# Four projections of the mixer as pairs of 64-column matmuls

## The chip, the cores and the metric

The kernel runs on one core of a Trainium2 chip. The metric is device time in microseconds, from the launch to the end of the last instruction; lower is better. Before the change the median of three runs is 1047.87 us (1047.5 to 1049.43).

## The reference

One step of a small streaming encoder with one layer. A prompt of 16 meta tokens and 1024 tokens, and a sample of 64 tokens, go through a mixer and then through a mixture of experts; all values are fp32 and D is 1024.

```python
xn = rmsnorm(x, norm_mix)
u, q, k, v, r, z = split(xn @ w_in)               # 512, 256, 256, 512, 512 and 16 columns
pool_y = pool_mix(u, prefix, w_pool) * pool_scale  # windows of 2, 4, 8 and 16 tokens
log_a = log_sigmoid(z @ w_gate_up + b_gate) / 16
o, s_new = gla_chunked(q / 8, k, v, log_a, s0)     # 4 heads, chunks of 64 tokens
o = rmsnorm_head(o) * gla_norm * silu(r)
h = x + concat(pool_y, o) @ w_out
h = h + hier_moe(rmsnorm(h))                       # best group of 4, then 2 of its 8 experts
y = rmsnorm(h) * norm_final
```

An expert is `(silu(x @ w_eg) * (x @ w_eu)) @ w_ed`, with 512 inner columns.

## The kernel before

It is written engine by engine: each of the five engines has its own program, and semaphores tie them together. The order of the work on TensorE is the order in which its program is written; no scheduler moves anything.

The tokens form 9 tiles of 128. The first half of the program, the mixer, goes through `body(i)` once for each tile: tiles 0 and 1 are written out, tiles 2 to 7 are one hardware loop, tile 8 is written out again. The second half goes through the 32 experts, two to an iteration of a loop.

On TensorE `body(i)` runs in this order: `proj_z`, the z projection, in four strips of 32 columns (L1404); `proj_qk_gate`, which projects q and k in four blocks of 128 features and puts, after the first block, the head means of the tile before (`head_means`, L1512) and the gate's two products (L1422); `ranks(i - 2)`, two short bf16 products for the routing of an earlier tile (L1558, L1559); `proj_u`, four blocks; `mark(i - 2)`, two short products with 96 columns of weights (L1564); `proj_r`, four blocks; `project_out(i - 1)`, 16 products with 512 moving columns (L1515); `pool_mix` (L1453), `proj_v` (L1446), transposes (L1375), and the attention's small products (L1474 to L1506). `ranks` and `mark` are there from tile 2 on. Tile 0 has neither them nor `head_means` nor `project_out`; it has four transposes of the pooling history (`turn_history`, L1375) between `proj_u` and `proj_r`, and `proj_v` follows `proj_r`.

The q, k, u and r projections all go through the helper `features` (L1394): for each of the 8 slices `k` of D it loads a block of 128x128 weights from `w_in_sb` and streams the 128 tokens of `xnT` through it, adding up in a part of a PSUM bank. That is 12 blocks of features, 96 products, for each tile. The weights of `w_in` stay in SBUF, in the tensor `arena`, for all tiles; when the last tile has read them, the first experts' weights are loaded over them.

The experts' first products (`up`, L1693) are written with two strips of 64 columns, their second (`down`, L1705 and L1712) with strips of 32.

Of the kernel before, what the change touches and what calls it, by code (L numbers as in the profile page):

```python
# [28 lines left out]
P = 128  # L29
D = 1024  # L30
KD = D // P
SEQ = 1024
SAMPLE = 64
CHUNK = 64
# [17 lines left out]
U0, Q0, K0, V0, R0, Z0 = (0, D_POOL, D_POOL + D_QK, D_POOL + 2 * D_QK, D_POOL + 2 * D_QK + D_V, D_POOL + 2 * D_QK + 2 * D_V)  # L52
# [135 lines left out]
def build(nc, x_all, state_pool, state_gla, norm_mix, w_in, w_gate_up, b_gate, w_pool, pool_scale, gla_norm, w_out,  # L188
# [5 lines left out]
    with ExitStack() as ctx:  # L194
        def sb(name, shape, dt=F32):
            return ctx.enter_context(nc.sbuf_tensor(name, shape, dt))
# [4 lines left out]
        bank = [ctx.enter_context(nc.psum_tensor(f"bank{n}", [P, 512], F32)) for n in range(8)]  # L201
# [8 lines left out]
        w_in_sb = arena[:, 0:KD * D_IN].rearrange("p (k n) -> p k n", k=KD)  # L210
# [36 lines left out]
        xnT = sb("xnT", [P, KD, P])  # L247
# [1123 lines left out]
        def _(pe):  # L1371
            mm = nc.tensor.matmul

            def turn(out, src, n):
                return nc.tensor.transpose(out, src, ident[0:n, 0:n])  # L1375
# [12 lines left out]
                        last = turn(bank[half][:, k * P:(k + 1) * P], xs[:, 4 * half + k, :], P)  # L1388
                    last.then_inc(s["pe_xT"], 1)

            def features(out, a, b):

                for k in range(KD):
                    last = mm(out, w_in_sb[:, k, a:b], xnT[:, k, :], start=k == 0, stop=k == KD - 1)  # L1394
                return last

            def proj_z(i, first=False):
# [10 lines left out]
            def proj_qk_gate(i, first=False):  # L1408
                if first:
                    pe.wait_ge(s["w_qk_in"], 16)  # L1410
                else:
                    pe.wait_ge(s["sA_ready"], i)
                for m in range(2 * PAIRS):
                    last = features(bank[2][:, m * P:(m + 1) * P], Q0 + m * P, Q0 + (m + 1) * P)
                    if m == 0:
                        if not first:
                            head_means(i - 1)
                        if first:
                            pe.wait_ge(s["gate_small_in"], 16 * GATE_SMALL)
                        pe.wait_ge(s["z_ready"], i + 1)  # L1420
                        for g in range(PAIRS):
                            gate = mm(bank[3][:, (1 + g) * P:(2 + g) * P], w_up_sb[:, g * P:(g + 1) * P], z_sb[:, :], start=True, stop=True)  # L1422
                        gate.then_inc(s["pe_gate"], 1)
                last.then_inc(s["pe_qk"], 1)

            def proj_u(i, first=False):
                if first:
                    pe.wait_ge(s["w_u_in"], 16)
                else:
                    pe.wait_ge(s["mixo_ready"], i)  # L1430
                for m in range(NG):
                    last = features(bank[4][:, m * P:(m + 1) * P], U0 + m * P, U0 + (m + 1) * P)
                last.then_inc(s["pe_u"], 1)

            def proj_r(i, first=False):
                if first:
                    pe.wait_ge(s["w_r_in"], 16)
                for m in range(HEADS):
                    last = features(bank[5][:, m * P:(m + 1) * P], R0 + m * P, R0 + (m + 1) * P)
                last.then_inc(s["pe_r"], 1)  # L1440

            def proj_v(i, a, b, first=False):
# [67 lines left out]
            def head_means(j):  # L1510
                pe.wait_ge(s["osq_ready"], 2 * j + 2)
                mm(bank[5][:, :], one_dv[:, :], osq[:, :, :].rearrange("p h n -> p (h n)"), start=True, stop=True).then_inc(s["pe_ones"], 1)  # L1512
# [59 lines left out]
            def body(i, first=False, second=False, last=False):  # L1572
                ranking = not (first or second)
                proj_z(i, first)
                proj_qk_gate(i, first)
                if ranking:
                    ranks(i - 2)
                proj_u(i, first)
                if first:
                    pe.wait_ge(s["state_small_in"], 16 * STATE_SMALL)  # L1580
                    turn_history()
                if ranking:
                    mark(i - 2)
                proj_r(i, first)
                if not (first or last):
                    project_out(i - 1)
# [60 lines left out]
            for n in range(2):  # L1647
                for g in range(NG):
                    last = turn(bank[4 + 2 * n][0:HIST, g * P:(g + 1) * P], u_keep[:, n, g, :], P)
# [14 lines left out]
            for half in range(2):  # L1664
                for k in range(4):
                    last = mm(first_bank[half][:, k * BLOCK:(k + 1) * BLOCK], hs[:, 4 * half + k, :], first_sel, start=False, stop=True,
                              skip_group_check=True)
# [91 lines left out]
            with pe.If(n_x > 0):  # L1759
                with pe.Fori(0, EXTRA) as n:  # L1760
                    with pe.If(n < n_x):
                        pe.wait_ge(s["x_rows"], 16 * n + 16)
                        for half in range(2):
                            for k in range(4):
                                c = (4 * half + k) * P
                                last = turn(bank[half][:, k * BLOCK:(k + 1) * BLOCK], rows[0][:, c:c + P], BLOCK)
# [63 lines left out]
```

## Time and profile before

| | us |
|---|---|
| median of 3 runs | 1047.87 |
| lowest and highest | 1047.5, 1049.43 |
| profiled execution, first to last instruction (its span) | 1045.4 |
| TensorE busy with matmuls | 1016.8 |
| TensorE busy with weight loads | 809.1 |
| VectorE, ScalarE, GpSimd busy | 403.5, 243.8, 105.6 |

The page gives no other time of the profiled execution than its span, 1045.4 us. The median of the runs is 2.5 us above it, which is what lies around the instructions.

[...]

### The profile page before, as it was taken

What the parts mean: (1) busy time and instruction counts of PE and PEld (TensorE: products, weight loads), DVE (VectorE), ACT (ScalarE), POOL (GpSimd) and SP (SyncE); (2) the same over time, 40 slices, a digit from 0 to 9 for tenths busy, and PEclk for the clock granted to TensorE, in tenths of its full rate; (3) what the DMA queues carried; (4) which work ended last, traced back from release to release, by engine and by line L of the source; (5) the groups of instructions that cost most, each with busy time, mean ns of one, the idle gap of its engine ahead of it and who ended that gap; (6) DMA issues with size and microseconds to landing.
All of it is one profiled execution on the core that took longest, in us unless ns stands there. A gap on an engine that the chain in (4) does not pass through costs nothing.

```text
span 1045.4 us, 33263 instructions
## 1 busy us (share of the span) xinstructions
PE 1016.8 (97%) x14818; PEld 809.1 (77%) x14818; DVE 403.5 (39%) x911; ACT 243.8 (23%) x531; POOL 105.6 (10%) x171
## 2 busy tenths in 40 slices
PE   8999999999999999999999999999999999999977
PEld 7786868686867677748888898888888888988843
DVE  2333534444444444427532332332322323323237
ACT  2352332323232322121111111111111111111125
POOL 0110101010101010101111011111110110111000
PEclk9999999999999999999999999999999999999989
DMA  9911010000000001084999999999999999999949
GB/s 331 350 57 41 1 41 0 40 0 40 0 40 0 40 0 40 29 334 177 413 417 425 418 424 419 419 423 417 423 418 417 424 415 426 416 415 423 382 184 392
DMA packets 54292, 263.23 MB, mean 252 GB/s; under 512 B 11368, under 2 KB 13992, under 8 KB 46026
## 3 DMA queue, kind: packets, MB, share of 16 engines
q1 hardware_dynamic: 43466, 235.12, 55.2%
q0 software_dynamic: 8192, 18.06, 4.5%
q10 hardware_dynamic: 2592, 9.44, 2.2%
q8 instruction: 32, 0.52, 0.2%
q14 instruction: 10, 0.08, 0.0%
HBM read 247.11 MB, written 27.19 MB: 262 GB/s over the span
## 4 chain that ended last, share of the span: by engine, by line
PE 85%; DMA 11%; DVE 1%; issue 1%; ACT 1%; SPq 0%; DVEq 0%; ACTq 0%
PE bank L1693 23%; PE bank L1394 19%; PE bank L1515 11%; DMA arena<-in_w_ed 10%; PE bank L1705 9%; PE bank L1446 6%; PE bank L1712 5%; PE bank L1375 3%; PE bank L1495 1%; DMA arena<-in_w_in 1%; PE bank L1776 1%; PE bank L1453 1%; PE bank L1512 1%; PE bank L1785 1%; PE bank L1784 1%
## 5 line engine op out<-in xcount | busy, mean ns | idle before, releaser
L1394 PE MATMUL bank<-xnT,arena 128*128 128x128 f32 x1728 | 201.0, 277 | 3.3 <-DMA arena<-in_w_in 1.9
L1394 PEld LDWEIGHTS bank<-xnT,arena 128*128 128x128 f32 x1728 | 196.8, 193 | 5.7 <-DVE sA L943 3.5
L1693 PEld LDWEIGHTS bank<-xnT,arena 128*64 128x64 f32 x4096 | 156.4, 137 | 8.2 <-issue 7.0
L1693 PEld LDWEIGHTS bank<-hnT,arena 128*64 128x64 f32 x4096 | 156.3, 137 | 7.3 <-issue 7.3
L1693 PE MATMUL bank<-xnT,arena 128*64 128x88 f32 x4096 | 159.5, 239 | 1.6 <-issue 1.6
L1693 PE MATMUL bank<-hnT,arena 128*64 128x88 f32 x4096 | 159.3, 239 | 0.4 <-issue 0.4
L1210 DVE TENSOR_SCALAR mixT<-mixT 128x352 f32<-128x352 f32 x32 | 14.2, 445 | 308.1 <-ACT mixT L797 308.1
L1515 PE MATMUL bank<-arena,mixT 128*128 128x512 f32 x256 | 111.7, 593 | 0.0
L1515 PEld LDWEIGHTS bank<-arena,mixT 128*128 128x128 f32 x256 | 47.9, 190 | 57.2 <-issue 57.1
L1705 PE MATMUL bank<-arena,osq 128*32 128x384 f32 (+1 forms) x768 | 85.7, 487 | 2.6 <-DMA arena<-in_w_ed 2.6
L1705 PE MATMUL bank<-arena,silu_r 128*32 128x384 f32 (+1 forms) x768 | 85.7, 487 | 0.6 <-DMA arena<-in_w_ed 0.5
L1712 PE MATMUL bank<-arena,silu_r 128*32 128x256 f32 (+1 forms) x384 | 86.1, 380 | 0.0
L1712 PE MATMUL bank<-arena,osq 128*32 128x256 f32 (+1 forms) x384 | 85.9, 380 | 0.0
L1211 DVE RECIPROCAL mixT<-mixT 128x352 f32<-128x352 f32 x32 | 75.3, 2353 | 1.1
L1446 PE MATMUL bank<-arena,xnT 128*128 128x512 f32 x144 | 64.8, 592 | 0.0
L802 ACT ACTIVATE kz_v<-bank 88x384 f32<-88x384 f32 x32 | 13.8, 482 | 171.6 <-PE bank L1712 171.6
L1712 PEld LDWEIGHTS bank<-arena,silu_r 128*32 128x32 f32 (+1 forms) x384 | 40.0, 107 | 17.4 <-issue 0.5
L1712 PEld LDWEIGHTS bank<-arena,osq 128*32 128x32 f32 (+1 forms) x384 | 40.0, 107 | 16.2
L802 ACT ACTIVATE hs<-bank 88x384 f32<-88x384 f32 x31 | 13.5, 482 | 167.5 <-PE bank L1712 167.5
L529 POOL TENSOR_TENSOR window_work<-window_work 128x568 f32<-128x568 f32 x9 | 10.2, 1132 | 397.5 <-ACT window_work L670 397.5
L1446 PEld LDWEIGHTS bank<-arena,xnT 128*128 128x128 f32 x144 | 26.0, 190 | 25.8 <-issue 25.8
L1705 PEld LDWEIGHTS bank<-arena,osq 128*32 128x32 f32 (+1 forms) x768 | 28.6, 107 | 12.8 <-issue 2.6
(259 smaller groups left out, 993.1 us busy)
## 6 DMA issues: line engine op xcount, KB each, us to landing
arena<-in_w_eg SPq DMA_DIRECT2D x32, 2048.0 KB, 21.5
arena<-in_w_eu SPq DMA_DIRECT2D x32, 2048.0 KB, 22.9
arena<-in_w_ed SPq DMA_DIRECT2D x32, 2048.0 KB, 21.8
hn_rows<-hs ACTq DMA_DIRECT2D x18, 512.0 KB, 3.4
arena<-pick_rows SPq DMA_DIRECT2D x18, 512.0 KB, 10.3
arena<-in_w_in SPq DMA_DIRECT2D x3, 2048.0 KB, 11.8
arena<-in_w_out SPq DMA_DIRECT2D x1, 4096.0 KB, 13.3
out_y_prompt<-arena SPq DMA_DIRECT2D x8, 512.0 KB, 5.9
```

Source lines behind the costliest of these rows:

```text
L802: A(ye[b][0:BLOCK, half * OWN:(half + 1) * OWN], bank[6 + half][0:BLOCK, 0:OWN], ACT.Copy).then_inc(s["ye_ready"], 1)
L1210: moe.then(V.tensor_scalar(gs[:, 0:NH], sig[:, 0:NH], 1.0, None, ALU.add))
L1211: moe.then(V.reciprocal(gs[:, 0:NH], gs[:, 0:NH]))
L1375: return nc.tensor.transpose(out, src, ident[0:n, 0:n])
L1394: last = mm(out, w_in_sb[:, k, a:b], xnT[:, k, :], start=k == 0, stop=k == KD - 1)
L1446: last = mm(bank[6][:, :], xnT[:, k, :], w_in_sb[:, k, V0:R0], start=k == 0, stop=k == KD - 1)
L1453: last = mm(bank[4][:, g * P:(g + 1) * P], w_pool_sb[:, g, :], pooled[:, g, :], start=True, stop=True)
L1495: mm(o_of(r)[:, p, :], v_sb[:, h * DV:(h + 1) * DV], sc[:, h, :], start=p == 0, stop=False, skip_group_check=True)
L1515: return mm(out[:, :], mix[:, k, :], w_out_sb[:, k, n * 512:(n + 1) * 512], start=k == 0, stop=k == KD - 1)
L1693: last = mm(out[q * SW:(q + 1) * SW, n * BLOCK:(n + 1) * BLOCK], w[:, k, m * P + q * SW:m * P + (q + 1) * SW], rowsT[b][:, k, :], start=k ...
L1705: last = mm(bank[6 + half][a:z, 0:OWN], tokens(k, g), wd[b][:, k, half * OWN:(half + 1) * OWN], start=k == 0, stop=k == KF - 1)
L1712: return mm(bank[n][STORE:STORE + z - a, c:c + REST], tokens(k, g), wd[b][:, k, 2 * OWN:D], start=k == 0 and c == 0, stop=k == KF - 1, ski ...
```

## The change

`features` takes the number of a bank and of a block and issues two products where it issued one: one with the first 64 columns of the weights, whose result goes to partitions 0 to 63 of the bank, and one with the other 64, to partitions 64 to 127. `xnT` is streamed by both. The calls of `proj_qk_gate`, `proj_u` and `proj_r` are adapted; everything else stands as it was.

```diff
-            def features(out, a, b):
+            def features(n, m, a):
 
                 for k in range(KD):
-                    last = mm(out, w_in_sb[:, k, a:b], xnT[:, k, :], start=k == 0, stop=k == KD - 1)
+                    for q in range(2):
+                        last = mm(bank[n][q * CHUNK:(q + 1) * CHUNK, m * P:(m + 1) * P], w_in_sb[:, k, a + q * CHUNK:a + (q + 1) * CHUNK],
+                                  xnT[:, k, :], start=k == 0, stop=k == KD - 1)
                 return last
...
-                    last = features(bank[2][:, m * P:(m + 1) * P], Q0 + m * P, Q0 + (m + 1) * P)
+                    last = features(2, m, Q0 + m * P)
...
-                    last = features(bank[4][:, m * P:(m + 1) * P], U0 + m * P, U0 + (m + 1) * P)
+                    last = features(4, m, U0 + m * P)
...
-                    last = features(bank[5][:, m * P:(m + 1) * P], R0 + m * P, R0 + (m + 1) * P)
+                    last = features(5, m, R0 + m * P)
```

The order of the work stays; lines behind `features` stand two further down. TensorE, in the loop over tiles 2 to 7, from the z projection to the output projection. A row is a line, what is written and read, the partitions and columns of the result, and the count of products. Before:

```order
L1404 MATMUL bank<-xnT,arena 32x128 x8
L1394 MATMUL bank<-xnT,arena 128x128 x8
L1511 ISA
L1512 MATMUL bank<-osq,one_dv 128x512
L1420 REGISTER_ALU
L1422 MATMUL bank<-z_sb,w_up_sb 128x128 x2
L1394 MATMUL bank<-xnT,arena 128x128 x24
L1558 MATMUL bank<-M_bf,before_bf 128x32
L1559 MATMUL bank<-M_bf,ones_bf 128x32
L1394 MATMUL bank<-xnT,arena 128x128 x32
L1564 MATMUL bank<-M_tok,at_rank 96x32 x2
L1394 MATMUL bank<-xnT,arena 128x128 x32
```

The same place in the changed kernel:

```order
L1406 MATMUL bank<-xnT,arena 32x128 x8
L1395 MATMUL bank<-xnT,arena 64x128 x16
L1513 ISA
L1514 MATMUL bank<-osq,one_dv 128x512
L1422 REGISTER_ALU
L1424 MATMUL bank<-z_sb,w_up_sb 128x128 x2
L1395 MATMUL bank<-xnT,arena 64x128 x48
L1560 MATMUL bank<-M_bf,before_bf 128x32
L1561 MATMUL bank<-M_bf,ones_bf 128x32
L1395 MATMUL bank<-xnT,arena 64x128 x64
L1566 MATMUL bank<-M_tok,at_rank 96x32 x2
L1395 MATMUL bank<-xnT,arena 64x128 x64
```

Nothing has moved, but the rows of `features` count twice as many products with 64 result partitions each, and the rows between them have 128 or 96.

TensorE again, tile 0, from the z projection to the v projection. Before:

```order
L1404 MATMUL bank<-xnT,arena 32x128 x8
L1394 MATMUL bank<-xnT,arena 128x128 x8
L1422 MATMUL bank<-z_sb,w_up_sb 128x128 x2
L1394 MATMUL bank<-xnT,arena 128x128 x56
L1375 MATMUL bank<-cst,osq 128x15 x4
L1394 MATMUL bank<-xnT,arena 128x128 x32
L1446 MATMUL bank<-arena,xnT 128x512 x6
```

After:

```order
L1406 MATMUL bank<-xnT,arena 32x128 x8
L1395 MATMUL bank<-xnT,arena 64x128 x16
L1424 MATMUL bank<-z_sb,w_up_sb 128x128 x2
L1395 MATMUL bank<-xnT,arena 64x128 x112
L1375 MATMUL bank<-cst,osq 128x15 x4
L1395 MATMUL bank<-xnT,arena 64x128 x64
L1448 MATMUL bank<-arena,xnT 128x512 x6
```

Here too only the number and width of the products of `features` differ.

## Rows read from the trace of the kernel before

**Rows 1.** The page: span, busy time of TensorE, granted clock in 40 slices.

```profile
span 1045.4 us, 33263 instructions
...
PE 1016.8 (97%) x14818; PEld 809.1 (77%) x14818; DVE 403.5 (39%) x911; ACT 243.8 (23%) x531; POOL 105.6 (10%) x171
...
PEclk9999999999999999999999999999999999999989
```

**Rows 2.** Waits of TensorE: total us, times, longest us.

```profile
PE bank L1394 <- DMA arena<-in_w_in: 1.9, 1, 1.9
PE bank L1394 <- DVE sA L943: 1.4, 7, 0.2
```

**Rows 3.** Stretches: us, busy PE, PEld, DVE, ACT, POOL, PEclk, DMA share, GB/s.

```profile
285.00:330.00 45.00, 44.62 (x416) 35.03 (x415) 18.66 (x66) 14.65 (x29) 3.12 (x4) 1.00 0.06 23
...
480.00:1000.00 520.00, 514.84 (x10787) 445.01 (x10788) 172.53 (x276) 77.22 (x190) 72.91 (x122) 1.00 0.99 408
```

**Rows 4.** Groups: partitions*columns of weights, moving shape, count, busy us, mean ns.

```profile
L1394 PE MATMUL bank<-xnT,arena 128*128 128x128 f32 x1728 | 201.0, 277 | 3.3 <-DMA arena<-in_w_in 1.9
L1394 PEld LDWEIGHTS bank<-xnT,arena 128*128 128x128 f32 x1728 | 196.8, 193 | 5.7 <-DVE sA L943 3.5
```

**Rows 5.** Timeline of PE, tile 6 and on: start us, length us, work, count.

```profile
301.76 0.38 PE L1375 MATMUL bank<-cst,k_dec 128*128 128x128 f32 x2
302.07 0.46 PE L1474 MATMUL bank<-q_wide,k_i 64*64 64x64 f32 x16
...
304.07 1.16 PE L1495 MATMUL bank<-sc,kz_v 128*128 128x128 f32 x8
...
305.81 0.64 PE L1404 MATMUL bank<-xnT,arena 128*32 128x128 f32 x16
306.67 2.05 PE L1394 MATMUL bank<-xnT,arena 128*128 128x128 f32 x16 [0.21 <-DVE sA L943]
...
309.42 0.61 PE L1422 MATMUL bank<-z_sb,w_up_sb 128*128 128x128 f32 x4
309.86 5.52 PE L1394 MATMUL bank<-xnT,arena 128*128 128x128 f32 x48
315.22 0.18 PE L1558 MATMUL bank<-M_bf,before_bf 128*128 128x32 bf16 x1
...
315.28 7.39 PE L1394 MATMUL bank<-xnT,arena 128*128 128x128 f32 x64
322.50 0.45 PE L1564 MATMUL bank<-M_tok,at_rank 128*96 128x32 f32 x4
322.79 7.39 PE L1394 MATMUL bank<-xnT,arena 128*128 128x128 f32 x64
...
358.16 2.05 PE L1394 MATMUL bank<-xnT,arena 128*128 128x128 f32 x16 [0.21 <-DVE sA L943]
```

**Rows 6.** Timelines of 578.4 to 578.8 and 584.2 to 584.9, two experts.

```profile
578.16 0.55 PE L1693 MATMUL bank<-hnT,arena 128*64 128x88 f32 x10
...
578.64 0.37 PE L1375 MATMUL bank<-cst,window_work 88*128 88x88 f32 x2
...
584.41 0.38 PE L1712 MATMUL bank<-arena,silu_r 128*24 128x256 f32 x1
...
584.72 0.37 PE L1693 MATMUL bank<-xnT,arena 128*64 128x88 f32 x4
```

**Rows 7.** Timeline of 306.18 to 307: the last rounds of a z projection.

```profile
305.94 0.52 PE L1404 MATMUL bank<-xnT,arena 128*32 128x128 f32 x12
```

**Rows 8.** Tile 0: timeline of PE, and a stretch as in rows 3.

```profile
14.48 1.06 PE L1422 MATMUL bank<-z_sb,w_up_sb 128*128 128x128 f32 x4
...
28.97 7.41 PE L1394 MATMUL bank<-xnT,arena 128*128 128x128 f32 x64
...
13.40:16.70 3.30, 3.30 (x18) 3.30 (x17) 1.19 (x5) 0.00 (x0) 0.00 (x0) 0.50 1.05 398
```

**Rows 9.** Waits of TensorE over the whole run, as in rows 2.

```profile
PE bank L1693 <- issue: 1.9, 3, 1.1
```

## The prediction, as it was put on record before the changed kernel ran

> **What bounds the kernel now.** I read the page first: TensorE is busy for 1016.8 of 1045.4 us and its clock is full nearly everywhere [rows 1]. So what counts is how closely its instructions follow one another. The table by stretches says the same of the mixer and of the experts: 44.6 of 45 us in a stretch of a little under one tile, 514.8 of 520 us with the experts, where the DMA engines are also at 0.99 of their time [rows 3]. Third the waits: in the mixer TensorE waits 1.9 us once for weights of tile 0, and 1.4 us in seven pieces of at most 0.2 us for VectorE's `sA`, always ahead of the q projection [rows 2]. No other wait stands between `features` and the work around it, so a time added to or taken from TensorE there moves the end one for one. The experts follow rigidly: their first weights can be loaded only when tile 8 has read `w_in`, which shifts with the mixer, and TensorE starts on them later by the same amount.
>
> The line that changes has 1728 records (864 products) and 201.0 us [rows 4], about 23 us in each tile.
>
> **The gain inside a block.** From rows 5, the 64 records of the u projection last 7.39 us; less the last one's 0.275 and a first distance of 0.19 there are 62 distances in 6.92 us, 111.7 ns each. I look for what sets them. The weight loads of this line are busy 196.8 us for 1728 records, 114 ns each [rows 4]: a load of 128 columns takes as long as the stream of 128 tokens, and the next matmul follows its end. With narrower weights the load drops out. In the z projection, four strips of 32 columns, each with 128 moving columns, 12 records last 0.52 us; less 0.273 and the small offsets of the strips (0.027) that is 0.22 us for two rounds, 109 to 110 ns a round of four [rows 7]. The experts' pairs of 64 columns come at (0.55 - 0.239 - 0.007) / 4 = 76 ns for 88 moving columns [rows 6]; from 88 to 128 columns 40 more at 0.833 ns (the slope between the 76 ns and the 109 of rows 7) give 109.3. Both say that strips lie beside each other, and that a pair takes 109.3 ns where one record took 111.7. Gain: 2.4 ns for each of 1728 records less those next to a border and those at half clock, about 1700: **4.1 us**. It can't be much more, since 128 moving columns took 109 in every form of the trace, and it is at least nothing.
>
> **The cost at the borders.** Every place where the width of the weights in use changes shows a hole. Into narrow: the last transpose of `k_dec` starts at 301.76 + 0.11 = 301.87, the 64x64 products at 302.07, 0.20 later, where 0.11 is the distance without a change [rows 5]. With the experts the last 256-column record starts at 584.41 and the first pair at 584.72: 0.31, which is 0.21 of streaming and again 0.09 to 0.10 [rows 6]. Behind it the first distance is 0.37 - 0.239 - 0.007 = 0.125 where 0.076 is usual, since the first half load has nothing to lie under: 0.05 more. Into wide: last pair at 578.16 + 0.31 = 578.47, the transposes at 578.64, 0.17 for a stream of 0.073: again 0.10 [rows 6]. Then the wide load is exposed, and it costs more: the eight records at 304.07 last 1.16 us, 0.885 between the first and last start, where seven distances of 0.112 make 0.78: 0.10 more; the same at 306.67 (sixteen records, 2.05 us) [rows 5]. A border thus costs 0.14 us into 64 columns (0.25 against 0.11) and 0.20 us into 128 (0.31 with the second strip's offset, against 0.11). The change of 96 to 128 columns of weights costs none: of the four records at 322.50 (0.45 us, 0.25 the last) the last starts 0.20 in, two of its distances being 85 ns, and 322.79 is again 85 ns later [rows 5], so `mark` counts as wide.
>
> [...]
>
> Now the new borders of one tile from 2 to 8, by the order of the work:
> - Head means and gate, between the first and second block: one into wide and one into narrow, 0.20 + 0.14 = +0.345 us.
> - `ranks`: before, from the last record ahead (0.11 before 315.22) to 315.28 and the longer first distance behind (0.19 for 0.11) it takes 0.245 us [rows 5]. After: 0.21 to the first load, two bf16 loads and short streams of about 0.03 each, a drain of 0.12, a half load of 0.05: 0.435. +0.19.
> - `mark`: before 0.396 + 0.08 = 0.475; after 0.21 + a load of 0.083 + three distances of 0.085 + 0.12 + 0.05 = 0.72. +0.245.
> - r to the output projection (v in tile 8), into wide: +0.205.
> - z to q: this border was there, but the load behind it is now half as long, and behind the wait for `sA`: -0.06.
>
> Sum +0.925 us a tile, for seven tiles 6.5 us. Tile 1 has only the first, fourth and fifth: +0.49. [...] At half clock I put the excursion at 0.40 to 0.75 us and take 0.58; the transposes of the history (15 rows) were a border before, since the 64 records behind them last 7.41 us with a first distance of 0.21 [rows 8], so there the change gives 0.06 back; z to q gives 0.08 back; the border into `proj_v` costs 0.20. Together +0.64.
>
> Borders 6.5 + 0.49 + 0.64 = **7.6 us**, gain 4.1 us, balance **+3.5 us**. The bounds: if only the drains count, 55 new borders at 0.095 are 5.2 us and the balance +1.1; if each costs as the dearest one (0.20), 11 us and +7. I stay with 7.6, since each of its terms has a row of the same kind.
>
> What of this lies beside other work? The waits for `sA` end before the first block and the new holes come after it, so they hide none. VectorE and ScalarE get q, k, u and r 0.2 to 0.9 us later, but are wanted only after the output and v projections, some 20 us on. Instructions: a pair issues twice as many as a block did, one matmul or load each 27 ns; the experts do it each 19 ns (38 per record of both) with no hole inside a loop.
>
> Span 1045.4 + 3.5 = 1048.9 us, and with the 2.5 us around it **1051.4 us** against the median of 1047.87.
>
> **The rivals.**
> 1. *Code runs short.* The experts written out ahead of the loop have three gaps of 1.9 us in all that nothing else explains [rows 9]; twice the instructions in tiles 0, 1 and 8 and in the loop's first pass could bring such gaps to the mixer. For it: DMA is near its limit in tile 0 [rows 8] as with the experts. Against: tile 0 has no such gap now, its only wait being for weights [rows 2]. At 0.6 us a gap, two to six gaps: 1053 to 1055.
> 2. *The drain alone.* If the exposed loads come out hidden, only 5.2 us stand against 4.1: 1049.0 us, not to be told from before.
> 3. *The borders are about rows, not columns.* Some holes of the trace change the rows of the weights too (64x64). Were that what costs, only the gain would be left: 1047.9 - 4.1 = 1043.8 us, faster. It decides from where the new borders cost under 0.075 us each. Against: in rows 6 the change is in columns alone and costs 0.14.
> [...]
>
> [...]
>
> **How the numbers follow.** My forecast 0.71 (own range 1050.0 to 1053.0), rival 1 0.11, rival 2 0.11, rival 3 0.05, rival 4 0.02. About 0.2%, 2.1 us, is what a measurement can tell from no change, so slower begins at 1050.0. Of my forecast 0.64 lies above that and 0.07 within, since its terms may be off by 1 us and the runs spread by 1.9. Slower 0.64 + 0.11 + 0.02 = 0.77; within 0.07 + 0.11 = 0.18; faster 0.05. The range reaches from rival 2 to the upper end of rival 1: 1048.6 to 1055.0.
>
> **What would show it.** In the changed profile pairs 109 ns apart; 0.20 us from the last pair to the head means, the ranks' first product, `mark` and the output projection, with a long first distance behind; a tile from 2 to 7 longer by 0.925 less 0.46, so 51.95 us where it was 51.49 (the q blocks of tiles 6 and 7 start at 306.67 and 358.16 [rows 5]); the experts' stretch as long as before. I am wrong if the pairs stay at 112 (then 1055.5), if the holes are absent, or if the experts give the shift back.

## The result, and the profile after

The changed kernel takes 1052.43 us (median of 7 runs, 1050.12 to 1054.09) against 1048.70 us for the kernel before in its 7 runs. The ratio is 1.0032, with a 95% interval of 1.0019 to 1.0046. The forecast was 1051.4 us against the 1047.87 known then, a ratio of 1.0034. In a second series of 11 runs the ratio was 1.0027 (1.0017 to 1.0037). The change makes the kernel slower by about 3 us (3.4 by the first ratio, 2.8 by the second): a third of a percent, small but clear of the spread.

The page after, where it answers to [rows 1, 4]; PE is TensorE's matmuls, PEld its weight loads, and a group gives the weights' partitions and columns, the count, the busy us and the mean ns:

```profile
span 1052.2 us, 36719 instructions
...
PE 1020.6 (97%) x16546; PEld 805.2 (77%) x16546; DVE 402.4 (38%) x911; ACT 244.0 (23%) x531; POOL 105.9 (10%) x171
...
L1395 PE MATMUL bank<-xnT,arena 128*64 128x128 f32 x3456 | 198.2, 275 | 3.9 <-DMA arena<-in_w_in 2.5
L1395 PEld LDWEIGHTS bank<-xnT,arena 128*64 128x64 f32 x3456 | 190.1, 138 | 8.1 <-DVE sA L943 3.6
```

The line of `features` has twice the records (an fp32 product stands as two of them: 864 products and 1728 records before, 1728 and 3456 now) and is busy for 198.2 us where it was 201.0 [rows 4]. Read alone this group says that the change works. TensorE as a whole is nevertheless busy 3.8 us longer. The holes at the borders count as busy time, since they lie under records that still run: a record lasts 275 ns, a border 200. Another part of the 3.8 us is a longer stay at half clock in this profile's tile 0, which has nothing to do with the change (see the last experiment). A reader who goes by busy time sees neither the holes nor the cause; only the distances between starts show them. The records of a stream overlap: the 3456 of `features`, 275 ns each, make 950 us, and the line is busy for 198.2. So in a merged row of equal instructions the distance is the row's length, less the length of one, divided by the count less one.

The timeline of TensorE in tile 6, for [rows 5]: start, length, line, work, count.

```profile
310.44 1.97 PE L1395 MATMUL bank<-xnT,arena 128*64 128x128 f32 x32 [0.21 <-DVE sA L943]
312.34 1.12 PE L1514 MATMUL bank<-osq,one_dv 128*128 128x512 f32 x2
313.30 0.61 PE L1424 MATMUL bank<-z_sb,w_up_sb 128*128 128x128 f32 x4
313.84 5.46 PE L1395 MATMUL bank<-xnT,arena 128*64 128x128 f32 x96
319.23 0.19 PE L1560 MATMUL bank<-M_bf,before_bf 128*128 128x32 bf16 x1
319.27 0.18 PE L1561 MATMUL bank<-M_bf,ones_bf 128*128 128x32 bf16 x1
319.38 7.21 PE L1395 MATMUL bank<-xnT,arena 128*64 128x128 f32 x128
326.52 0.53 PE L1566 MATMUL bank<-M_tok,at_rank 128*96 128x32 f32 x4
326.97 7.21 PE L1395 MATMUL bank<-xnT,arena 128*64 128x128 f32 x128
334.11 11.43 PE L1517 MATMUL bank<-arena,mixT 128*128 128x512 f32 x26
```

Inside a block: the 128 records of u last 7.21 us. Less one record (0.272), the second strip's offset (0.007) and a first distance of 0.153 there are 62 distances in 6.78 us, 109.3 ns a pair where a whole record took 111.7. At the borders: the last record ahead of the head means starts at 310.44 + 1.97 - 0.272 = 312.14, the head means at 312.34, 0.20 later; their second record follows 1.12 - 0.592 = 0.53 behind the first where it was 0.43, the exposed load. The last record of r starts at 326.97 + 7.21 - 0.272 = 333.91 and the output projection at 334.11, again 0.20, with the same 0.53 to its second record. Into narrow: the gate's last record starts at 313.30 + 0.61 - 0.275 = 313.635 and the pairs at 313.84, 0.205 later. The weight loads show what lies behind a border: `one_dv` begins to load at 312.34 us, together with its own first product, where the kernel before began at 308.45, 0.11 us ahead of the product at 308.56.

From that q block to the next tile's is 51.92 us, where it was 51.49.

### The profile page after: what moved, and what is told of

Same layout as the page of the kernel before. It is cut to its first block, busy times and chain, and to the rows that moved or that the text cites. A ratio compares the mean times of both kernels' runs of the same rounds, so it can differ in the third digit from the quotient of the medians.

```text
span 1052.2 us, 36719 instructions
## 1 busy us (share of the span) xinstructions
PE 1020.6 (97%) x16546; PEld 805.2 (77%) x16546; DVE 402.4 (38%) x911; ACT 244.0 (23%) x531; POOL 105.9 (10%) x171
## 4 chain that ended last, share of the span: by engine, by line
PE 85%; DMA 11%; DVE 1%; issue 1%; ACT 1%; SPq 0%; DVEq 0%; ACTq 0%
PE bank L1695 23%; PE bank L1395 19%; PE bank L1517 11%; DMA arena<-in_w_ed 10%; PE bank L1707 9%; PE bank L1448 6%; PE bank L1714 5%; PE bank L1375 3%; PE bank L1497 1%; DMA arena<-in_w_in 1%; PE bank L1514 1%; PE bank L1778 1%; PE bank L1455 1%; PE bank L1785 1%; PE bank L1787 1%
## 5 line engine op out<-in xcount | busy, mean ns | idle before, releaser
L1395 PE MATMUL bank<-xnT,arena 128*64 128x128 f32 x3456 | 198.2, 275 | 3.9 <-DMA arena<-in_w_in 2.5
L1395 PEld LDWEIGHTS bank<-xnT,arena 128*64 128x64 f32 x3456 | 190.1, 138 | 8.1 <-DVE sA L943 3.6
L1695 PEld LDWEIGHTS bank<-xnT,arena 128*64 128x64 f32 x4096 | 156.6, 137 | 9.9 <-issue 8.1
L1714 PEld LDWEIGHTS bank<-arena,osq 128*32 128x32 f32 (+1 forms) x384 | 40.0, 107 | 16.2
L529 POOL TENSOR_TENSOR window_work<-window_work 128x568 f32<-128x568 f32 x9 | 10.2, 1135 | 402.2 <-ACT window_work L670 402.2
L797 ACT ACTIVATE mixT<-bank 128x352 f32<-128x352 f32 x32 | 14.9, 464 | 101.2 <-PE bank L1695 101.2
```

The lines of the kernel that those rows point to most:

```text
L797: A(sig[:, 0:NH], bank[2 + b][:, 0:NH], ACT.Exp, scale=-1.0).then_inc(s["sig_ready"], 1)
L1395: last = mm(bank[n][q * CHUNK:(q + 1) * CHUNK, m * P:(m + 1) * P], w_in_sb[:, k, a + q * CHUNK:a + (q + 1) * CHUNK], xnT[:, k, :], start=k ...
L1695: last = mm(out[q * SW:(q + 1) * SW, n * BLOCK:(n + 1) * BLOCK], w[:, k, m * P + q * SW:m * P + (q + 1) * SW], rowsT[b][:, k, :], start=k ...
L1714: return mm(bank[n][STORE:STORE + z - a, c:c + REST], tokens(k, g), wd[b][:, k, 2 * OWN:D], start=k == 0 and c == 0, stop=k == KF - 1, ski ...
```

## The experiments

To compare stretches, each profile was cut at the starts of the z projections. In us, with the kernels of the experiments below; "half clock" is the time in tile 0 with the granted clock at 0.50:

| kernel | tile 0 | half clock in it | tile 1 | tile 5 | tile 6 | tile 7 | tile 8 to the experts | experts, first to last | rest |
|---|---|---|---|---|---|---|---|---|---|
| before | 39.41 | 3.41 | 50.98 | 51.50 | 51.49 | 51.46 | 77.30 | 500.19 | 59.15 |
| before, again | 41.24 | 6.83 | 50.98 | 51.49 | 51.55 | 51.41 | 77.32 | 500.04 | 59.25 |
| changed | 41.12 | 6.83 | 50.99 | 51.91 | 51.91 | 51.89 | 77.72 | 501.19 | 59.87 |
| changed, again | 37.80 | 0 | 51.00 | 51.90 | 51.92 | 51.89 | 77.73 | 500.57 | 59.81 |
| `alt` | 40.38 | 3.41 | 52.20 | 52.69 | 52.70 | 52.66 | 78.50 | 500.46 | 59.29 |
| `all64` | 39.00 | 0 | 50.64 | 50.94 | 51.00 | 50.92 | 77.58 | 501.22 | 59.70 |
| `all64_pv32` | 39.32 | 3.41 | 50.56 | 50.99 | 50.82 | 50.88 | 77.50 | 500.73 | 59.37 |
| `ur32` | 43.88 | 3.41 | 51.13 | 56.47 | 56.53 | 53.20 | 77.75 | 500.01 | 60.98 |
| `four32` | 49.38 | 3.41 | 50.97 | 59.55 | 58.58 | 53.55 | 77.67 | 500.81 | 59.05 |

Tiles 1 and 5 to 8 repeat to 0.06 us; tile 0, the experts and the rest don't.

**`alt`: many borders, a third of the gain.**

```diff
+                split = n in (4, 5) and m % 2 == 1
                 for k in range(KD):
...
-                    for q in range(2):
-                        last = mm(bank[n][q * CHUNK:(q + 1) * CHUNK, m * P:(m + 1) * P], w_in_sb[:, k, a + q * CHUNK:a + (q + 1) * CHUNK],
+                    for q in range(2 if split else 1):
+                        w = CHUNK if split else P
+                        last = mm(bank[n][q * w:(q + 1) * w, m * P:(m + 1) * P], w_in_sb[:, k, a + q * w:a + (q + 1) * w],
```

> Against the kernel before, only every second block of u and r (blocks 1 and 3) runs as pairs of 64 columns; q and k stay whole. That makes eight borders between 64 and 128 columns for a tile (four in, four out) and keeps a third of the gain. Theory (a border costs the drain and an exposed load: 0.14 us into 64 columns, 0.20 us into 128): 4 x 0.14 + 3 x 0.20 + 0.18 at mark less 64 x 0.0024 = +1.19 us for each of tiles 2 to 8, 1.2 for tile 1, 1.0 for tile 0: +10.5 us, ratio 1.010, a pitch of 52.7 us for a tile where it was 51.49. Rival (the drain alone, 0.095 us): +0.6 us a tile, +5.4 us, 1.005. Rival (borders between columns cost nothing): -1.4 us, 0.9987.

Measured: 1058.65 us, ratio 1.0087 (1.0070 to 1.0104). The interval takes in the 1.010 of the theory and shuts out 1.005 and 0.9987. The pitch, the time from one tile's start to the next one's, says it more sharply: 52.70 in tile 6, +1.21 for +1.19. Its u projection, one block whole, one in pairs, one whole, one in pairs:

```profile
322.23 7.81 PE L1397 MATMUL bank<-xnT,arena 128*128 128x128 f32 x96
329.97 0.53 PE L1568 MATMUL bank<-M_tok,at_rank 128*96 128x32 f32 x4
330.33 7.81 PE L1397 MATMUL bank<-xnT,arena 128*128 128x128 f32 x96
```

7.81 us where it was 7.39 [rows 5], though two of its four blocks are in pairs and should save 0.08 (32 times 2.4 ns): three borders cost 0.50, for 0.14 + 0.20 + 0.14 = 0.48. Nothing but the width of the weights changes there. That rules out the 0.095 us ahead of the first start alone (three times 0.095; the expectation's "drain") and borders of rows only.

**`all64`: the gain without the borders.** The four kinds of products between the blocks are written in strips of 64 as well. `mark` needs 128 columns for two strips; its second strip reads 32 columns past its own, whose results nobody reads. The tensor of its weights is made 32 columns wider for that. The first two of the four edits:

```diff
-                            gate = mm(bank[3][:, (1 + g) * P:(2 + g) * P], w_up_sb[:, g * P:(g + 1) * P], z_sb[:, :], start=True, stop=True)
+                            for q in range(P // SWF):
+                                gate = mm(bank[3][q * SWF:(q + 1) * SWF, (1 + g) * P:(2 + g) * P], w_up_sb[:, g * P + q * SWF:g * P + (q + 1) * SWF],
+                                          z_sb[:, :], start=True, stop=True)
...
-                mm(bank[5][:, :], one_dv[:, :], osq[:, :, :].rearrange("p h n -> p (h n)"), start=True, stop=True).then_inc(s["pe_ones"], 1)
+                for q in range(P // SWF):
+                    last = mm(bank[5][q * SWF:(q + 1) * SWF, :], one_dv[:, q * SWF:(q + 1) * SWF], osq[:, :, :].rearrange("p h n -> p (h n)"),
+                              start=True, stop=True)
+                last.then_inc(s["pe_ones"], 1)
...
```

> The changed kernel, with the products between the blocks of features written in 64-column strips too: head means, gate, ranks (two strips each) and mark (two strips, 128 columns of weights instead of 96). So no border lies between the z projection and the output projection. Theory: the gain of 0.46 us a tile stays, three excursions go, ranks and mark are shorter by 0.1 us each since half loads are exposed instead of whole ones, r to out costs 0.205 and z to q gives 0.06: -0.5 us a tile for tiles 2 to 8, -0.3 for tiles 0 and 1: -4.1 us, ratio 0.996, a pitch of 51.0 us. Rival (a pair costs a little more than it gives wherever it stands, the borders are only part of it): a ratio of 1.000 or more.

Measured: 1045.20 us, ratio 0.9952 (0.9938 to 0.9967); pitch 51.00, 50.94 and 50.92 in tiles 6, 5 and 7, tile 1 0.34 shorter. The interval takes in the 0.996 of the theory and shuts out the rival's 1.000. The same place in tile 6:

```profile
303.93 1.97 PE L1399 MATMUL bank<-xnT,arena 128*64 128x128 f32 x32 [0.21 <-DVE sA L945]
305.72 1.03 PE L1521 MATMUL bank<-osq,one_dv 128*64 128x512 f32 x4
306.58 0.61 PE L1429 MATMUL bank<-z_sb,w_up_sb 128*64 128x128 f32 x8
307.02 5.41 PE L1399 MATMUL bank<-xnT,arena 128*64 128x128 f32 x96
312.26 0.18 PE L1571 MATMUL bank<-M_bf,before_bf 128*64 128x32 bf16 x2
312.29 0.19 PE L1571 MATMUL bank<-M_bf,ones_bf 128*64 128x32 bf16 x2
312.32 7.19 PE L1399 MATMUL bank<-xnT,arena 128*64 128x128 f32 x128
319.33 0.38 PE L1578 MATMUL bank<-M_tok,at_rank_wide 128*64 128x32 f32 x8
319.54 7.19 PE L1399 MATMUL bank<-xnT,arena 128*64 128x128 f32 x128
326.65 4.56 PE L1526 MATMUL bank<-arena,mixT 128*128 128x512 f32 x10
```

From the last q block's pairs to `ranks` and on to u there is no hole: 312.26, 312.29, 312.32, where the changed kernel has 319.23, 319.27 and 319.38 with 0.205 ahead. From the first q pair to the output projection it is 22.72 us, against 23.67 in the changed kernel and 23.34 before. The pairs are the same in both, so what made the change slow were the borders and not the pairs. This version beats both kernels, though only by half a percent.

**`all64_pv32`: one border more away.**

```diff
-                        mm(o_of(r)[:, p, :], v_sb[:, h * DV:(h + 1) * DV], sc[:, h, :], start=p == 0, stop=False, skip_group_check=True)
+                        w = 32 if after_router else P
+                        for q in range(P // w):
+                            mm(o_of(r)[q * w:(q + 1) * w, p, :], v_sb[:, h * DV + q * w:h * DV + (q + 1) * w], sc[:, h, :], start=p == 0, stop=False,
+                               skip_group_check=True)
```

> The version with 64-column strips from z to the output projection, and in tiles 1 to 7 also the product of scores and v (128x128, four of them, L1495 in the kernel before) in four strips of 32, the width of the router's products ahead of it, so that one more border goes: the drain of 0.095 and up to 0.08 of the exposed load. Theory: pitch 50.96 to 50.75 us, -1.2 us in all, ratio to before about 0.994. Rival (TensorE waits there for the masked scores anyway): pitch unchanged at 50.96, ratio 0.9952.

Measured: 1045.20 us, ratio 0.9964 (0.9953 to 0.9975), pitch 50.82 to 50.99: 0.06 us a tile on the mean of the three, not 0.2; the interval shuts out the 0.994 of the theory. The two engines' timelines show why:

```profile
302.21 0.27 PEld L1505 LDWEIGHTS bank<-sc,kz_v 128*32 128x32 f32 x12 [0.15 <-DVE sc L960]
```

```profile
301.52 0.63 DVE L960 COPY_PREDICATED sc<-causal_i,bank 64x128 f32<-64x128 int32 x2
```

VectorE masks the scores until 301.52 + 0.63 = 302.15, and the first load starts at 302.21. The rival was right: the border was hidden behind a wait for the operand. Only the shorter load was left to gain, and in the time it can't be told from `all64`. Over tiles 1 to 7 together nothing is left of it, 356.7 us against 356.4, as tile 2 takes 51.89 us where it was 51.08; the one wait there that `all64` lacks is a stop of 0.5 us (`issue` means that the profile shows nothing it waited for):

```profile
PE bank L1517 <- issue: 0.5, 1, 0.5
```

**`four32`, `all32` and `ur32`: narrower strips.** `four32` puts `SWF = 32` and `for q in range(P // SWF)` into `features`; `all32` is `all64` with 32; `ur32` takes 32 for u and r alone:

```diff
-                    for q in range(2):
-                        last = mm(bank[n][q * CHUNK:(q + 1) * CHUNK, m * P:(m + 1) * P], w_in_sb[:, k, a + q * CHUNK:a + (q + 1) * CHUNK],
+                    w = CHUNK if n == 2 else 32
+                    for q in range(P // w):
+                        last = mm(bank[n][q * w:(q + 1) * w, m * P:(m + 1) * P], w_in_sb[:, k, a + q * w:a + (q + 1) * w],
```

> The changed kernel, but features uses four strips of 32 columns instead of two of 64. Theory: a round of four takes 109.3 ns like a pair, the borders stay where they are and the exposed load into narrow is 0.02 us shorter, so the pitch of a tile is within 0.1 us of the changed kernel's 51.92 and the ratio to before 1.003. Rival (the instructions set the pace, eight a round at 27 ns each): a round of 218 ns, some +180 us, 1.17. [...]

> As all64, but with strips of 32 columns (four for features, head means, gate and ranks, three for mark), so that z to q is no border either. Theory: -0.6 us a tile, -4.9 us, ratio 0.9953, pitch 50.9 us. Rival (the loop's code is now too long to stay, or the instructions are issued too slowly): slower than all64, ratio 1.00 to 1.02, with instruction DMAs in the middle of the mixer.

> The changed kernel with u and r in four strips of 32, q and k in two of 64: 1756 instructions of matmuls and weight loads in a pass of the tile loop, where the changed kernel has 1244, the experts' loop 1346 and the version with four strips throughout 2012. A look at where the loop's code stops staying. [...]

Measured: `four32` 1090.86 us, ratio 1.0379 (1.0357 to 1.0402); `all32` 1102.76, 1.0508 (1.0491 to 1.0525); `ur32` 1081.13 in its one run. The strips are not at fault: in tile 1 of `four32`, which is written out ahead of the loop, the pitch is 50.97 like the changed kernel's 50.99, and 596 of its records last 16.45 us, which is 109 ns for a round of four. So four strips of 32 go beside each other, and eight instructions in a round are no bound. What costs are stops. Waits of TensorE in `ur32` (total us, times, longest):

```profile
PE bank L1407 <- issue: 16.9, 5, 3.6
```

and in `four32`:

```profile
PE bank L1408 <- issue: 16.2, 5, 3.6
PE bank L1397 <- issue: 11.6, 9, 3.1
```

L1407 and L1408 are the z projection, the first work of a pass of the loop. L1397 is `features`, and most of its stops don't stand in the loop: from 0 to 51 us, that is in tile 0, which is written out, `four32` has

```profile
PE bank L1397 <- issue: 8.4, 4, 3.1
```

and `ur32` has 2.9 us in two stops in the same place, where the changed kernel has none. In the loop nine instruction DMAs of 16 KB run in the one pass of `ur32` from 274.3 to 330.8 us, and ten in one of `four32` (281 to 340.5 us). The queue's row of each, in this order:

```profile
q8 instruction: 9, 0.15, 1.1%
```

```profile
q8 instruction: 10, 0.16, 1.2%
```

The changed kernel has none on that queue between 160 and 410 us, nor has the kernel before. In each of the five holes of over 3 us at the turn of the loop, or at most 1.4 us behind it, the granted clock falls to 0.50 for 3.4 to 10.2 us, and at that level, as tile 0 of the changed kernel shows, a pair comes every 213 ns where it took 109.3. In `ur32` the stretch of 330 to 334 us shows one (us; busy PE, PEld, DVE, ACT, POOL; granted clock; DMA share; GB/s):

```profile
330.00:334.00 4.00, 3.18 (x40) 2.77 (x42) 2.31 (x14) 0.28 (x1) 0.00 (x0) 0.57 0.01 4
```

Counted in the traces, a pass has 1244 matmuls and weight loads in the changed kernel, 1268 in `all64` and 1316 in `all64_pv32`, and one iteration of the experts' loop has 1344 (the expectation has 1346). Their code is not fetched anew in every pass: from tile 3 to tile 7 there is no DMA on that queue in the first two and one in the third, and none with the experts of the kernel before from 600 to 800 us. With 1756 it is fetched anew in every pass: nine DMAs of 16 KB in each of the five from 160 to 444 us. The pitch of `ur32` is 56.47 and 56.53 us in tiles 5 and 6. Both expectations on `four32` fail, the theory's 1.003 by the stops and the rival's 218 ns and 1.17 by the 109 ns a round. For `all32` the theory (0.9953) failed; its rival has the instruction DMAs right, 46 from 160 to 410 us, but its 1.00 to 1.02 was too low. Nothing between 1344 and 1756 was tried.

**The two kernels again.**

> The kernel before, unchanged, for a second profile. The profile of the changed kernel was 6.8 us longer than that of before, though the timed runs put the change at about 3.4 us. Theory: the difference lies in stretches that vary by themselves from one execution to the next (the length of the half clock in tile 0, 3.41 or 6.83 us; code loading at the start of the experts; the end), and the pitch of tiles 1 to 8 repeats to 0.05 us (51.49 us for tiles 5 to 7). Rival: the change made the half clock longer, so that before shows 3.41 us or less again.

> The changed kernel, unchanged, timed again and profiled a second time. Theory: ratio 1.0032 within its interval, pitch of tiles 5 to 7 51.92 us; the stretch of half clock in tile 0 is 3.41 us or absent this time and the span nearer to 1049 than to 1052.2. Rival (the longer half clock belongs to the change): 6.83 us again.

Measured: spans 1047.0 and 1048.1 us, timed ratio 1.0027 (1.0017 to 1.0037). The stretch from 9 to 20 us, with the granted clock as the third number from the end, in the order before, before again, changed, changed again:

```profile
9.00:20.00 11.00, 8.58 (x72) 8.35 (x73) 1.67 (x6) 0.28 (x1) 0.00 (x0) 0.84 1.07 372
```

```profile
9.00:20.00 11.00, 7.60 (x58) 7.36 (x59) 1.45 (x6) 0.28 (x1) 0.00 (x0) 0.69 1.06 368
```

```profile
9.00:20.00 11.00, 7.65 (x82) 6.86 (x84) 2.02 (x7) 0.28 (x1) 0.00 (x0) 0.69 1.05 369
```

```profile
9.00:20.00 11.00, 8.33 (x145) 7.73 (x147) 1.95 (x7) 0.28 (x1) 0.00 (x0) 1.00 1.04 364
```

Each kernel shows two of the lengths 0, 3.41 and 6.83 us, so the rival falls: the longer half clock doesn't belong to the change. The first profile of the changed kernel met the longest, the first of before the middle one. Tile 0 also waits a different time for its weights in each profile, in the same order:

```profile
PE bank L1394 <- DMA arena<-in_w_in: 1.9, 1, 1.9
```

```profile
PE bank L1394 <- DMA arena<-in_w_in: 3.1, 1, 3.1
```

```profile
PE bank L1395 <- DMA arena<-in_w_in: 2.5, 1, 2.5
```

```profile
PE bank L1395 <- DMA arena<-in_w_in: 1.7, 1, 1.7
```

Of the half clock only what lies behind this wait is counted here. From the first q product to tile 1 the four take 36.87, 37.49, 38.00 and 35.45 us, with 3.41, 4.75, 5.95 and 0 us of half clock in them. Within each kernel that makes 0.43 to 0.46 us of time for each us at half clock. So the 1.7 us by which tile 0 differs between the first two profiles (39.41, 41.12) are chance: half clock for about 1.1 of them, and the wait for the other 0.6.

## Why the prediction was right

- **TensorE's distances bound the mixer, and a shift there moves the end.** From the z projection of tile 1 to the first expert it is 437.1 and 437.2 us in the two profiles of before and 440.1 in both of the changed kernel: +2.97. In the mixer from tile 1 on the waits of TensorE are the same ones as in [rows 2], `sA` again with 1.4 us in seven pieces (tile 0's wait for weights differs, see above).
- **The pair's distance.** 109.3 ns, as worked out from the narrower shapes of [rows 6, 7]. The prediction's evidence that the load held the whole block back was no evidence: the loads of [rows 4] last 193 ns each and overlap, so 196.8 us over 1728 is once more the distance between two of them and not the length of one. But `mark`, read record by record, shows the same thing. Its stream of 32 columns is short, one of its distances being 29 ns, and yet with 96 columns of weights its records come every 85 ns [rows 5], and in `all64` its pairs of 64 columns every 58 ns. That is 27 ns more for 32 columns of weights; from 96 to 128 columns it gives, as an estimate, 112 ns, the 111.7 of the whole block. From these distances I infer that the load sets the pace there, and that with 58 ns for a pair it no longer does. At half clock nothing is gained: whole record and pair both come every 213 ns in tile 0.
- **The borders.** Forecast 0.25 and 0.31 us in place of 0.11; measured 0.205 + 0.045 and 0.20 + 0.10. What the prediction and the expectations call the drain is the first part, 0.20 us less the usual 0.11; the runs show its length, not what TensorE does in it. `alt` shows the price at eight borders of columns alone. For a tile from 2 to 8 the balance was put at +0.465 us and is +0.42 on the mean (0.35 in tile 2, 0.50 in tile 3, 0.37 to 0.48 in the others, over both pairs of profiles). The largest part of the excess that can be named is `ranks`: its two products with their borders take 0.41 us, not 0.435.
- **Tiles 0 and 1.** Tile 1: +0.01 us for +0.03. Tile 0, from its first q product: 36.87 us with 3.41 us of half clock before, and after, between the 38.00 and 35.45 of the two profiles, 36.9 for the same 3.41. So about nothing, where +0.2 was forecast. No run shows the 0.58 us that the sum takes in tile 0 for the gate's two borders, nor its 0.40 to 0.75. In the first profile of the changed kernel the last pair ahead of the gate starts at 16.26 us and the first behind it at 17.76, with the granted clock at 0.50 throughout; before, at 0.50 too [rows 8], it was 14.27 and 15.34: 0.43 us more. The other terms of tile 0 weren't told apart; the 7.6 us of borders come out some 0.5 us too large in all.
- **The time around the instructions.** The 2.5 us that the sum adds to the span are not all that. In each run of the record the time is 1.8 to 1.9 us above its own span, and the other 0.7 of the 2.5 is that the profiled execution was shorter than the median one. The difference that was forecast doesn't hang on it. The median came out 1.0 us above the forecast while the kernel before was itself 0.8 us slower in this series.
- **The experts give nothing back.** Their stretch is 500.6 and 501.2 us against 500.0 and 500.2, and the rest 59.8 and 59.9 against 59.15 and 59.25. I had both as unchanged. In the first profile of the changed kernel the gaps that nothing else explains are of the size of the difference, 3.1 us for the 1.9 of [rows 9]:

```profile
PE bank L1695 <- issue: 3.1, 3, 2.2
```

In the second they are 1.3 us in all and the stretch is still 0.4 longer than before, so they aren't the whole of it. With `alt` the two stretches are 500.5 and 59.3, near those of before, though its mixer's code also grew. With `four32`, longer still, they are 500.8 and 59.05, and with `ur32` 500.0 and 61.0. So the length of the code alone doesn't decide it; what does isn't settled. The mixer's +2.97 us alone make up the timed +2.8 to +3.4, so on the average over the runs little is left for this part; two profiles of each kernel don't say how much.
- **The first rival, code runs short.** It expected such gaps in the mixer, and with 1244 instructions a pass there are none. Such gaps come all the same where there are more instructions: in `ur32` and `four32` in tile 0, with 2.9 and 8.4 us, and at the turn of the loop, with 16.9 and 16.2 us in five each, and the whole costs 32 and about 40 us and not 2 to 6.
- **The other rivals.** The drain alone and the borders of rows are shut out by `alt`, whose three borders cost 0.50 us, and halves that run one behind the other by the 109.3 ns of a pair. Nor does the count of instructions bound the pace, even at eight a round: four matmuls of `four32` take 109 ns, 27 each.
- **The border in its parts.** Behind a stream of 128 columns the first start in the other width comes 0.20 us after the last one, where 0.11 is usual. To that comes what the first load adds, which lies bare there: 0.05 us for 64 columns and 0.10 for 128.

## What to carry to other kernels

Splitting an fp32 product of 128x128x128 into two strips of 64 columns saves 2.4 ns of 111.7 on each of its two records; by the distances of `mark` (85 ns with 96 columns of weights, 58 ns a pair of 64) it is the weight load that no longer sets the pace. Each stay in another width among the strips costs 0.34 us, the gain of 140 records. So choose one width for a whole stretch of the program, the short products in it included, and let its ends fall where TensorE waits for an operand anyway: in `all64_pv32` one such border less gave 0.06 us a tile at most. And count the instructions of a loop before they are multiplied: a body whose code was fetched anew in every pass cost 32 us and more here, where the strips gave 4 to 5 at best.

## What the runs showed of the hardware that I had not expected

- The tile loop ran with 1244 and 1268 matmuls and loads a pass without its code being fetched again; with 1756 nine blocks of 16 KB are fetched in each pass, and TensorE stands for 3.2 to 3.6 us at the turn of the loop.
- How long the same program stays at half clock differs from one execution to the next: 0 or 6.83 us in tile 0 of the changed kernel, 3.41 or 6.83 us in that of the kernel before. A microsecond there cost 0.43 to 0.46 us of time.
- A change from 96 to 128 columns of weights shows no hole (85 ns from `mark` to the next block before, [rows 5]); one from 64 to 128 does (0.20 us).
